# The first attention projections of a two-layer diffusion backbone: key pair by stream, query pair over all tokens

## What was changed

Unit 0's two outputs are projected alone, still by stream, once unit 0 is split. `qa0` and `qa1` follow, each over all 512 tokens, with the sum of squares of `ckv` between them. On VectorE the low part of unit 1 moves from behind piece 5 to behind all 16 pieces; on ScalarE its high part moves from behind piece 3 to behind piece 11, and the squares of `qa1` move behind the root of `ckv` and the high part of unit 3.

```diff
@@ Plan
         put("qa0", 0, "cq_f", 2)
+        put("ss kv", 5, "lat_root", 1)
         put("qa1", 1, "cq_f", 3)
-        put("ss kv", 5, "lat_root", 1)
@@ ScalarE
-            norm_hi(0, {3: 1})
+            norm_hi(0, {11: 1})
             hi_static(2)
 ...
             latent_squares("qa0", 0)
-            latent_squares("qa1", 1)
             wait_full(act, "ss kv")
             act.activation(RSTD[:], bank("ss kv"), ACT.Sqrt, bias=EPSC, scale=1.0 / P).then_inc(lat_root, 1)
             hi_static(3)
+            latent_squares("qa1", 1)
             act.wait_ge(cq_f, 1)
@@ VectorE
-            norm(0, {1: 0, 5: 1})
+            norm(0, {1: 0})
+            lo_static(1)
             lo_static(2)
@@ TensorE
+            wait_unit(U_KV)
+            project_normed(0, ("ckv", "pe"), ((U_KV, 0), (U_KV, KD)))
             wait_unit(U_Q)
-            project_normed(0, ("ckv", "pe", "qa0", "qa1"), ((U_KV, 0), (U_KV, KD), (U_Q, 0), (U_Q, KD)))
+            project("qa0", U_Q, 0, HHI, HLO, KD)
             pe.wait_ge(lat_sq, 1)
             one("ss kv", bank("ss kv"), ONES, TMP[:, 2, :])
+            project("qa1", U_Q, KD, HHI, HLO, KD)
             pe.wait_ge(kpe_step, 1)
             one("swap k", bank("swap k"), PERM, KPE[:])
```

## The computation

```python
hl = modulate(rms_norm(x, norm1_g[i]), sh1_l, sc1_l)          # 256 latent tokens
hc = modulate(rms_norm(ctx, norm1_g[i]), sh1_c, sc1_c)        # 256 context tokens
...
q = (rms_norm(h @ w_dq, g_q) @ w_uq).reshape(b, n, MLA_HEADS, MLA_QK)      # w_dq: 1024 x 256
...
kv_a = h @ w_dkv                                                           # w_dkv: 1024 x (128 + 64)
c_kv = rms_norm(kv_a[..., :MLA_KV_LORA], g_kv)
k_pe = kv_a[..., MLA_KV_LORA:]
kv = (c_kv @ w_ukv).reshape(b, n, MLA_HEADS, MLA_NOPE + MLA_V)
```

## Where the time went without the edit

| what | value |
|---|---|
| median of 3 runs | 1992.46 us (1989.72 to 1995.25) |
| the profiled execution's own time | 1994.73 us |
| its span in the trace | 1992.5 us |
| its mean granted TensorE clock | 0.969 |
| TensorE matmul busy | 1838.5 us (92%) |
| TensorE weight load busy | 1440.9 us (72%) |
| VectorE busy | 1400.6 us (70%) |
| ScalarE busy | 1105.8 us (55%) |
| share of TensorE in the chain that ended last | 82% |

### One profiled run, no edit

The page is one execution under the profiler, slowest core; times in us unless marked ns, Lnnn a source line. Parts: engine busy times, 40 slices in busy tenths (PEclk is TensorE's granted clock), DMA queues, the critical chain, the costliest instruction groups (busy, mean ns, idle before and its releaser), DMA issues.

```text
span 1992.5 us, 24645 instructions
## 1 busy us (share of the span) xinstructions
PE 1838.5 (92%) x8596; PEld 1440.9 (72%) x8596; DVE 1400.6 (70%) x1321; ACT 1105.8 (55%) x1062; POOL 133.4 (7%) x136
## 2 busy tenths in 40 slices
PE   3878888899999997886999999999999999999997
PEld 1634445788888886765788888888888888888885
DVE  4566664633333336897888888888888888888885
ACT  4325443332122225665677677777777777677774
POOL 1011110000000002432000000000000000000000
PEclk9889999999999998988999999999999999999998
DMA  8154463132323232132698998998989889899892
GB/s 347 45 209 169 149 252 143 49 124 73 100 97 102 69 116 84 64 106 102 262 368 343 335 364 326 362 342 343 370 316 369 347 334 366 316 370 353 326 375 106
DMA packets 65991, 467.88 MB, mean 235 GB/s; under 512 B 7184, under 2 KB 8336, under 8 KB 10896
## 3 DMA queue, kind: packets, MB, share of 16 engines
q1 hardware_dynamic: 58496, 414.70, 54.9%
q0 software_dynamic: 7440, 52.43, 6.9%
HBM read 466.05 MB, written 1.05 MB: 234 GB/s over the span
## 4 chain that ended last, share of the span: by engine, by line
PE 82%; DVE 9%; ACT 4%; issue 3%; DMA 2%; POOL 0%; DVEq 0%; POOLq 0%; ACTq 0%
PE PS L1556 19%; PE PS L1557 19%; PE PS L1558 19%; PE PS L1945 5%; PE PS L1949 5%; PE PS L1947 5%; PE PS L1585 1%; DVE WLO L1006 1%; PE PS L1930 1%; PE PS L1717 1%; PE PS L1737 1%; PE PS L1716 1%; PE PS L1857 1%; DVE RSTD L1178 1%; DMA X<-x_t 1%
## 5 line engine op out<-in xcount | busy, mean ns | idle before, releaser
L1488 DVE TENSOR_TENSOR WLO<-RAW,WHI 128x2048 fp32r<-128x2048 f32 x333 | 766.2, 2303 | 127.8 <-ACT WHI L928 126.4
L928 ACT ACTIVATE WHI<-RAW 128x2048 fp32r<-128x2048 f32 x333 | 638.5, 1918 | 205.5 <-PE PS L1558 97.7
L1556 PE MATMUL PS<-WHI,HHI 128*128 128x512 f32 x896 | 359.7, 401 | 0.8 <-DVE HLO L1442 0.8
L1557 PE MATMUL PS<-WLO,HHI 128*128 128x512 f32 x896 | 354.0, 395 | 0.0
L1558 PE MATMUL PS<-WHI,HLO 128*128 128x512 f32 x896 | 353.9, 395 | 0.0
L1556 PE MATMUL PS<-HHI,WHI 128*128 128x512 f32 (+1 forms) x688 | 241.6, 351 | 21.0 <-DVE WLO L1006 11.3
L1557 PE MATMUL PS<-HLO,WHI 128*128 128x512 f32 (+1 forms) x688 | 240.3, 349 | 0.0
L1558 PE MATMUL PS<-HHI,WLO 128*128 128x512 f32 (+1 forms) x688 | 238.8, 347 | 0.0
L1558 PEld LDWEIGHTS PS<-WHI,HLO 128*128 128x128 f32 x896 | 168.4, 188 | 40.7
L1556 PEld LDWEIGHTS PS<-WHI,HHI 128*128 128x128 f32 x896 | 168.5, 188 | 40.2 <-DVE WLO L1488 1.9
L1557 PEld LDWEIGHTS PS<-WLO,HHI 128*128 128x128 f32 x896 | 168.6, 188 | 37.8
(11 more groups left out here) (286 smaller groups left out, 2208.4 us busy)
## 6 DMA issues: line engine op xcount, KB each, us to landing
RAW<-moe_w SPq DMA_DIRECT2D x336, 1024.0 KB, 4.8
RAW<-w_units SPq DMA_DIRECT2D x46, 1024.0 KB, 4.8
RAW<-ada_w POOLq DMA_DIRECT2D x42, 1024.0 KB, 6.7
RAW<-w_units SPq DMA_DIRECT2D x12, 832.0 KB, 4.3
FIRST<-ada_w POOLq DMA_DIRECT2D x6, 1024.0 KB, 21.0
X<-x_t POOLq DMA_DIRECT2D x1, 2048.0 KB, 16.5
RAW<-w_units SPq DMA_DIRECT2D x2, 640.0 KB, 3.9
out<-ACC SPq DMA_DIRECT2D x1, 1024.0 KB, 4.5
```

The source lines that it names most:

```text
L928: act.activation(WHI[:, c % RING, :], RAW[:, c, :], ACT.Copy).then_inc(e_hi, 1)
L1488: dve.tensor_tensor(WLO[:, c % RING, :], RAW[:, c, :], WHI[:, c % RING, :].bitcast(F32), ALU.subtract).then_inc(e_lo, 1)
L1556: pe.matmul(out, whi, mhi, start=first, stop=False)
L1557: pe.matmul(out, whi, mlo, start=False, stop=False)
```

## On the chip

The edit hardly moved the run time (-0.16%).

The changed kernel takes 1988.61 us (median of 20 runs, 1986.11 to 1994.61), the kernel before 1992.05 us in the same series (20 runs, 1989.34 to 2000.48). The ratio is 0.9984, with a 95% interval of 0.9976 to 0.9991: faster by 3.4 us, where 10.5 were forecast.

The account below looks back on a forecast made before the run. TensorE's idle time until unit 1's split, then a ScalarE and VectorE chain before the values, were taken as bounds. Gains of 3.6, 6.7 and 0.6 sum to 10.9 us, taken as 10.5: 1982 us, 8 in 10 between 1977 and 1987.5.

Parts of the forecast that it names:

- The key pair starts sooner and the projections end 3.6 us sooner: In the projections: unit 0 split at 42.3 starts the key pair 6.7 us sooner; query pair ends near 70.3, not 73.9.
- the pair would start at half clock and then be fed by the norm: In the key projection: half clock at first (0.51), then paced by the norm, whose last piece lands near 55.8, not 58.1.
- the wait for the query unit's split: Ahead of the query projections: they must wait for unit 1's split behind the norm, until 58.1 us.
- Root, reciprocal and the split of unit 3 run under the second query output, 6.7 us: Ahead of the values: this `ckv` work overlaps `qa1`, so values start 3.1 us behind the projections instead of 9.8.
- The values at full clock, worth about 0.6: At the values: no long idle, so full clock from the start; the queries' reciprocal (3.35) limits the gain to about 0.6 us.
- All later work is released by this chain, so it should arrive at the end nearly whole: From the values to the kernel's end: of 10.9 us won early, 10.5 should remain, giving 1982 us.
- The rival named in the prediction: In the projections: key-pair gaps and unit 1's wait keep half clock, adding some 11 us, overlap lost: about 1994; no chance given.

## Review

### Why the prediction was wrong

The prediction said 1982 us, 10.5 us under the kernel before, as the sum of three terms in the first 95 us and the claim that the rest would pass them on. Measured were 1988.61 us and 3.4 us (ratio 0.9984, 0.9976 to 0.9991).

*The key pair starts sooner and the projections end 3.6 us sooner: right.* They end at 70.35 us in place of 73.9, forecast 70.3. The forecast that the pair would start at half clock and then be fed by the norm held as well, and so did the wait for the query unit's split, until 58.1 forecast and 58.37 measured.

*Root, reciprocal and the split of unit 3 run under the second query output, 6.7 us: right in the trace.* The values start 3.3 us behind the projections instead of 9.8 (forecast 3.1). With this part alone undone, the idle time ahead of the values was back at 6.08 us and the kernel took 1986.58 us instead of 1980.97. So about half of the stage's worth hangs on it.

*The values at full clock, worth about 0.6: right.* The values start 10.0 us sooner and the first product for the heads, behind them, 10.8 us sooner (82.29 us instead of 93.07), so this term gave 0.8. The sum of the three was 10.9.

*"All later work is released by this chain, so it should arrive at the end nearly whole": this step failed.* The main cause of the small gain is a stall of TensorE in the dense FFN, a stage that the change does not touch. Where that loop jumps back for its second pass, TensorE stands idle for 4.5 us and then runs some microseconds at half clock. From the last product of the first pass to ScalarE's first read of the second, 28.06 us pass instead of 22.18: 5.9 us given back. The cause is the place of the loop in TensorE's program. Projecting the queries over 512 tokens at once takes 48 products and 48 weight loads out ahead of the loop (24549 instructions instead of 24645), and yet one packet of 16 KB more went over the instruction queue, 38 instead of 37, and it lies in the idle time.

That the place decides is shown from three sides. With 96 idle instructions put ahead of the changed kernel, the gap and the extra packet are gone and it takes 1980.97 us, ratio 0.9948 (0.9934 to 0.9961), just under the 1982 forecast. With the query outputs by stream, which restores the count by real work, it takes 1981.26 us. And 160 idle instructions ahead of the kernel before put a gap of 4.96 us at the same point there, with 39 packets, one of them in the gap. It is not the time at which the jump is reached: by the last product of the first pass the kernels with the gap stand at 551.35 and 562.87 us, those without between 552.53 and 560.38 and at 564.95. It is not the split of VectorE that the profile names as the releaser either: in the kernel before, TensorE starts its second pass at 565.30, ahead of that split, which starts at 567.38.

The Trainium skill bears on this in "Runtime: NRT & Kernel Launch", section "Instruction fetch mechanics". It states that TensorE's instruction memory holds 2048 instructions and is refilled in blocks of 256 (16 KiB) ahead of the program, and that a taken branch whose target "isn't in the current 2-page window" waits until that code is fetched. The traces agree on the fetch: the extra packet is one of 16 KB and lies in the idle time. They do not bear out a window of two blocks: the loop's body, counted from the code, has 888 products with their weight loads, 1776 instructions and a few dozen for waits and registers, about seven such blocks, and five of the seven kernels measured here jumped back over it with no gap. An estimate from the page's 2048: the body comes close to that size, so how it lies on the blocks could decide. That is argued. What is shown is that the place decides, and that the stall comes with a fetch. A shift of 256 in all from the changed kernel's place (96 by the kernel before, 160 by waits) brought the stall back, which fits a period of one block; of the places between, those at 48, 96 and 97 were free and no others were tried.

The price of the stall depends on what it is set beside. The medians of the changed kernel with and without the 96 idle instructions differ by 7.6 us, the ratios by 7.2. With them ahead, the stretch from the last product to ScalarE's read takes 21.43 us (577.34 - 555.91), less than the 22.18 of the kernel before, so against that kernel the stall costs 6.6 us and not 5.9. The rest, 0.6 to 1.0 us, is less than the intervals of the two ratios, 3.0 and 5.4 us wide.

What stays open is the attention stage, which varies between executions. Between the heads and the FFN's jump the lead over the kernel before went from 10.8 to 13.6 us in the profiled execution of the changed kernel, and from 11.0 to 9.0 in that with 96 instructions ahead. Both are set beside one execution of the kernel before, of 1994.73 us, where its median is 1992.05. So the lead at the end of the traces, 7.2 us, is not the 3.4 of the medians. The 10.8 us won by the heads less the 5.9 given back leave 4.9, and the medians show 3.4; the 1.5 between them is half the width of the ratio's interval. The clock has a part in the variation, as told below; there it works against the kernel with 96 instructions ahead, and so does not explain why that one is faster.

The rival named in the prediction, that TensorE would stay at half clock through the query pair, did not come: its products of 512 columns stand 0.23 us apart, and the granted clock from 58.4 to 70 us is 1.00. Its price did not follow from its own terms either: 3.6 us won, 11 added and no overlap give about 2000 us, not 1994.

### What to carry to other kernels

A change that alters the number of instructions ahead of a long loop can cost or save a fetch where it jumps back; here, at one jump, it was 5.9 us, more than half of what was won. Look at the packets of the instruction queue before and after, and at TensorE's idle time at the first product of each later pass. If a gap appears there that the data don't explain, move the loop by a few dozen instructions, or take the form of the work that keeps the count, before the change is judged.

A releaser is inferred: where the same instruction ran before that releaser in the other kernel, it is not what was waited for.

### What the runs showed of the hardware

- At a jump back of TensorE's program 0.35 us passed from the last product to the first of the next pass where no packet of code came between them (564.95 to 565.30), and 4.92 us where one did (551.35 to 556.27), with the granted clock at 0.71 in the 5 us behind it.
- An instruction of TensorE that only waits, on semaphores long reached, is not free. With 96 of them ahead of the changed kernel its first product started at 13.61 us, and with 160 ahead of the kernel before at 20.43, both with nothing that the profile shows as waited for: 6.82 us for 64, 107 ns each. No packet of the instruction queue fell into the first 20.5 us of the latter.
- The same idle time does not always cost the clock, and why was not settled. Ahead of the heads' first products TensorE is idle for 2.80 us in both kernels below. In the changed kernel it goes on at full clock:

```profile
82.29 0.47 PE L1557 MATMUL PS<-CQHI,WHI 128*128 128x512 f32 x1 [2.80 <-ACT V L698]
82.60 0.39 PE L1558 MATMUL PS<-CQLO,WHI 128*128 128x512 f32 x1
```

With the 96 instructions ahead, nine products run at half clock (0.63 us each in place of 0.39), and the twelve of this group take 1.6 us more:

```profile
82.08 0.60 PE L1557 MATMUL PS<-CQHI,WHI 128*128 128x512 f32 x1 [2.80 <-ACT V L698]
82.48 0.63 PE L1558 MATMUL PS<-CQLO,WHI 128*128 128x512 f32 x1
```
